# Down weights laid out with four neighbouring rows per partition, and gate and up read in every fourth column

### Which function is being tuned?

```python
D_EXPERT = D_MODEL // 2          # 512 hidden features; D_MODEL is 1024
def expert_block(args):
    xblk, e = args
    return (jax.nn.silu(xblk @ w_gate[e]) * (xblk @ w_up[e])) @ w_down[e]
# w_gate, w_up: (32, 1024, 512); w_down: (32, 512, 1024)
```

### What does the change do?

Down is loaded like gate and up: partition p holds rows 4p to 4p+3, one run of 16 KB. Contraction step f of the down product then needs hidden features 4p+f on partition p. So gate and up are multiplied with their columns taken in steps of four: block f of the result holds columns f, f+4, f+8 and so on. The number and the sizes of the matrix products stay, and the down product and the transposes are untouched; the moving operand of gate and up is read in steps of 16 bytes where it was read in a run.

```diff
@@ load_expert, the same in load_ahead
-                    src = w[bass.ds(e, 1), :, :].rearrange(("o (p k) n -> p (o k) n", "o (k p) n -> p (o k) n")[j == 2], p=P)
+                    src = w[bass.ds(e, 1), :, :].rearrange("o (p k) n -> p (o k) n", p=P)
@@ gate_up
+                per_tile = FT // pc.tiles
                 for k in range(KT):
+                    weights = e_gu[it.p][:, :, k, :].rearrange("p m (i f) -> p m f i", f=FT)
                     for c in range(pc.tiles):
-                        out = psum[2 + pc.bank][c * pc.size:(c + 1) * pc.size, 0:2 * pc.ff].rearrange("p (m n) -> p m n", m=2)
-                        last = mm(out, rows[:, k, :], e_gu[it.p][:, :, k, c * pc.ff:(c + 1) * pc.ff],
+                        out = psum[2 + pc.bank][c * pc.size:(c + 1) * pc.size, 0:2 * pc.ff].rearrange("p (m f i) -> p m f i", m=2, f=per_tile)
+                        last = mm(out, rows[:, k, :], weights[:, :, c * per_tile:(c + 1) * per_tile, :],
                                   start=(k == 0), stop=(k == KT - 1))
```

More of the change, by code:

```diff
@@ L567, in load_ahead @@
                 dst = e_gu[p][:, j] if j < 2 else e_down[p]
-                sp.dma_start(dst, w[p].rearrange(("(p k) n -> p k n", "(k p) n -> p k n")[j == 2], p=P)).then_inc(e_in[p][j], 16)
+                sp.dma_start(dst, w[p].rearrange("(p k) n -> p k n", p=P)).then_inc(e_in[p][j], 16)
             n_dense = len(stream)
```

### What does the profiler show before the change?

One profiled execution on the slowest core, in us unless ns is written; L12 is line 12 of the kernel. 1 busy time (PEld: TensorE's weight loads), 2 busy tenths in 40 slices (PEclk: granted clock), 3 DMA queues, 4 the chain that ended last, 5 costly groups with the idle time before them and its releaser, 6 DMA issues.

```text
span 1628.9 us, 17192 instructions
## 1 busy us (share of the span) xinstructions
PE 1431.7 (88%) x6530; PEld 727.9 (45%) x6530; DVE 659.3 (40%) x1202; ACT 357.1 (22%) x778; POOL 111.0 (7%) x228
## 2 busy tenths in 40 slices
PE   4999999889999999999899989968997868879784
PEld 2544443555455534674554456433443323334341
DVE  5665101985257423331479955152211111111125
ACT  2443102662221143440410055010000000000001
POOL 3000000010100000000300000022000000000002
PEclk9999999999999999999999989979999979889897
DMA  9762323400167624002243221347999999999994
GB/s 343 269 215 90 103 103 121 105 1 1 53 221 232 195 84 146 1 1 104 96 137 104 103 104 67 141 168 261 414 415 416 411 413 415 414 416 420 417 404 181
DMA packets 100716, 338.15 MB, mean 208 GB/s; under 512 B 13629, under 2 KB 19566, under 8 KB 92057
## 3 DMA queue, kind: packets, MB, share of 16 engines
q1 hardware_dynamic: 83040, 307.24, 49.0%
q10 hardware_dynamic: 11848, 16.04, 2.8%
q0 software_dynamic: 5744, 13.74, 2.8%
HBM read 323.65 MB, written 17.24 MB: 209 GB/s over the span
## 4 chain that ended last, share of the span: by engine, by line
PE 67%; DMA 16%; DVE 12%; ACT 2%; issue 2%; SPq 1%; POOL 0%; DVEq 0%; ACTq 0%; POOLq 0%
PE bank L681 15%; DMA slots<-in_w_exp_up 12%; PE score_banks L673 11%; PE score_banks L1062 10%; PE score_banks L681 9%; DVE bufD L2116 5%; PE bank L1072 4%; PE bank L657 4%; PE bank L915 2%; PE score_banks L851 2%; PE score_banks L908 2%; DMA slots<-in_ada_w 2%; PE bank L855 2%; DVE bufD L1777 1%; PE score_banks L911 1%
## 5 line engine op out<-in xcount | busy, mean ns | idle before, releaser
L681 PE MATMUL bank<-slots 128*128 128x512 f32 x608 | 265.1, 594 | 4.4 <-ACTq L1272 2.5
L673 PE MATMUL score_banks<-slots 128*128 128x512 f32 (+1 forms) x584 | 247.5, 583 | 11.4 <-ACTq L1198 6.1
L1062 PE MATMUL score_banks<-slots,norm_row 128*64 128x512 f32 (+1 forms) x768 | 173.8, 624 | 44.0 <-DMA slots<-in_w_exp_up 39.3
L681 PEld LDWEIGHTS bank<-slots 128*128 128x128 f32 x608 | 114.0, 190 | 146.3 <-issue 143.0
L673 PEld LDWEIGHTS score_banks<-slots 128*128 128x128 f32 x584 | 113.5, 197 | 138.5 <-issue 128.7
L681 PE MATMUL score_banks<-slots 128*128 128x512 f32 (+1 forms) x384 | 157.3, 570 | 0.6 <-PE bank L681 0.3
L2216 DVE TENSOR_TENSOR mix<-probsT,score_banks 128x256 f32<-128x256 f32 (+1 forms) x39 | 14.4, 369 | 298.1 <-ACT probsT L1464 297.9
L1062 PEld LDWEIGHTS score_banks<-slots,norm_row 128*64 128x64 f32 (+1 forms) x768 | 60.7, 146 | 151.5 <-issue 151.1
L1072 PE MATMUL bank<-slots,mix 128*64 128x512 f32 (+1 forms) x864 | 116.5, 484 | 11.8 <-issue 10.0
L681 PEld LDWEIGHTS score_banks<-slots 128*128 128x128 f32 x384 | 74.5, 200 | 77.7 <-issue 77.7
L1464 ACT ACTIVATE probsT<-score_banks 128x256 f32<-128x256 f32 (+1 forms) x39 | 13.4, 343 | 426.4 <-PE score_banks L1062 426.4
(11 more groups left out here) (319 smaller groups left out, 1527.7 us busy)
## 6 DMA issues: line engine op xcount, KB each, us to landing
slots<-in_w_exp_down SPq DMA_DIRECT2D x32, 2048.0 KB, 35.4
slots<-in_w_exp_gate SPq DMA_DIRECT2D x32, 2048.0 KB, 29.2
slots<-in_w_exp_up SPq DMA_DIRECT2D x32, 2048.0 KB, 31.4
slots<-in_w_in SPq DMA_DIRECT2D x16, 2048.0 KB, 8.6
slots<-in_w_mod SPq DMA_DIRECT2D x24, 1024.0 KB, 5.1
slots<-in_ada_w SPq DMA_DIRECT2D x18, 1024.0 KB, 7.4
slots<-in_w_out SPq DMA_DIRECT2D x6, 2048.0 KB, 7.9
slots<-in_ada_w SPq DMA_DIRECT2D x3, 2048.0 KB, 20.4
```

The source lines that it names most:

```text
L673: last = mm(bank[:, cols], w[:, k, lo:lo + P], src[:, k, cols], start=(k == 0), stop=(k == kts - 1))
L681: last = mm(bank[:, 0:cols], src[:, k, t * P:(t + 1) * P], rhs(k), start=(k == 0), stop=(k == kts - 1))
L1062: last = mm(out, rows[:, k, :], e_gu[it.p][:, :, k, c * pc.ff:(c + 1) * pc.ff], start=(k == 0), stop=(k == KT - 1))
```

### How fast was the old version?

| | |
|---|---|
| median of 3 runs | 1627.28 us (1626.31 to 1631.76) |
| profiled execution | 1630.65 us, span 1628.9 us |
| mean granted TensorE clock | 0.946 |
| TensorE busy over the span | 1431.7 us (88%) |
| stretch 1446 to 1506 us | PE busy 50.20 of 60 us, clock 0.89, DMA share 1.02, 417 GB/s |
| stretch 1240 to 1320 us | 33.11 MB in all; the SyncE queue: 4032 packets, 31.10 MB, 94.4% of 16 engines |

### What did the forecast say?

The prediction took DMA to bound the expert stage; 0.5 to 0.9 us saved on down for each of 29 experts made 14 to 26 us. With free strides and 16 us gained it forecast 1611 us, range 1597 to 1642.

### Did it help?

New time over old: 1.0923, so slower.

The changed kernel takes 1780.53 us (median of 6 runs, 1775.54 to 1781.51) where the kernel before takes 1628.34: a ratio of 1.0923, 95% interval 1.0910 to 1.0937. It is 152 us slower. The profiled execution took 1781.51 us, with a span of 1779.7 us and a mean granted clock of 0.968.

The account below looks back on a forecast made before the run.

Parts of the forecast that it names:

- reading gate and up in every fourth column costs nothing: Gate and up products: the strided moving operand should add no time, as strided transpose loads took 0.12 us against 0.10.
- the slower side: Whole kernel: the outcome that the change makes it slower by over 0.3%, chance 0.24.
- forecast's strongest rival: Gate and up products take twice as long, TensorE 78 us per cycle against 65, kernel near 1715 us; slower outcomes 0.24.
- DMA set the pace: Expert stage, about 1120 to 1580 us: DMA is the bound, share near 1.02 at 411 to 420 GB/s.
- TensorE had room: Cycle of four experts: 65 us less 3.6 still exceeds TensorE's 51 to 54 us.
- gain from longer runs: Loads of down: 16 KB runs save 0.5 to 0.9 us per expert, 14 to 26 us over 29 experts.
- likeliest case: Whole kernel: strides are free and 16 us are gained, giving 1611 us.
- The forecast's second estimate: Loads of down, from packet counts in the steady stretch: down takes 5.5 us, a gain of 0.9 us per expert.

### Why was the prediction wrong?

**The direction was wrong, and one step decided it: that reading gate and up in every fourth column costs nothing.** The kernel took 1780.5 us where 1611 had been forecast. With the strided operand alone, and down loaded as before, it took 1779.4 us. So the stride is the main cause, and all of the loss. The 64 gate and up products of a 128-row expert went from 13.73 us to 28.84 at the same granted clock of 1.00.

**Why the step failed.** It rested on the weight loads of two kinds of transposes: those that read their stationary operand in steps of 32 bytes took 0.12 us each, those without a step 0.10. That was an observation about another operand. TensorE's moving operand behaves otherwise: with steps of 8 bytes 32 products took 7.20 us, with 16 bytes 14.40, with 32 bytes 14.69, and with none 6.87. The cost is a cliff between 8 and 16 bytes; steps between these were not tried. The prediction did say that no row had a strided moving operand, but gave the slower side only 0.24. The Trainium skill, on the page "Advanced Engine Details and Errata", section "SBUF Cachelines", states lines of 16 bytes and that at least two hits on a line are needed to hide the latency; the measured cliff agrees: two fp32 columns per 16 bytes run at 1.05 of the time of unit steps, one column at 2.10. The page "SBUF — State Buffer" of the Trainium skill, in the section on Door 1, says of the same lines that fp32 can be strided by 4 for free; the runs here contradict that for a moving operand, and the measurement decides: a step of 4 fp32 values doubled the time.

**The mechanism of the forecast's strongest rival was right and its size too small.** It said that gate and up would take twice as long and that a cycle of four experts would go from 65 to 78 us of TensorE, giving 1715 us (by its own terms 1718: seven cycles of 13 on 1627). The doubling came (2.10). The cycle became 81.4 us on average over five. What it had wrong is that it took all seven cycles as paced by DMA at 65 us. From the first gate and up product to the second set of 64, at the start of the experts, TensorE had hardly any spare time: the last cycle of that stretch took 51.8 us before and 80.2 after, and the whole stretch grew by 50 us. Five cycles then added 78.5 us (16 each, not 13), and the remaining products 26.

**The forecast said that DMA set the pace and that TensorE had room. Both were right of the kernel before, but the room was finite.** Gate and up became 210.7 us busier, and 65.2 us of earlier idle time ahead of them took up part of it. After that TensorE set the end: its busy time from 1240 to 1320 us is 78.25 of 80 us after, 61.57 before, while the DMA rate fell from 414 to 335 GB/s.

**The gain from longer runs had the right sign and was mis-sized.** 14 to 26 us were forecast, 16 in the likeliest case; with the runs of 16 KB alone the kernel was 5.2 us faster (0.9968, interval 0.9947 to 0.9988), 0.18 us per expert over 29 experts and not 0.5. The forecast had compared down in short runs with gate in long ones, read one after the other in the trace before at about 408 and 450 GB/s, and the difference did not carry over. The 450 was read too high: its ten slices of 0.5 us from 1021 us hold 2.27 MB, more than gate's 2.10. To the end of the load, the two slices behind them included (229 and 33 GB/s), 2.40 MB moved, and 104 of the 232 packets were under 8 KB, so part of it was still down's. Another reason shows in the trace of the kernel with the runs of 16 KB alone, in which down's 2.1 MB at 1102 to 1109 us are in long packets. Slices of 0.375 us, from 1100 to 1115 us:

```profile
GB/s 0 6 0 0 6 0 131 568 0 0 0 131 481 393 306 612 306 437 440 352 525 439 396 47 47 0 0 0 0 0 0 1 8 12 25 13 6 32 31 3
```

Peaks of 612 stand next to slices of 306: with 16 KB per packet the bytes of a packet fall into one slice, and a mean over a few slices can read too high. The queue's packet time for these 2.1 MB was 41.8% of 16 engines over 15 us, against 39.3% for the short runs in the same window before: no faster at all on its own. In the steady stream, the rate went from 414 to 419 GB/s. The forecast's second estimate, 0.9 us per expert from the number of packets, took its 0.58 us per long packet from the same 450 GB/s (4.65 us x 16 engines / 128 packets), so it was no independent check.

**In the changed kernel the gain was worth nothing**, because DMA no longer set the pace: 1779.4 us with short runs, 1780.5 with long ones.

### What carries over to other kernels?

A layout that makes a DMA's runs longer moves the stride to whoever reads the tile; cost that reader before the load, in its own operand role: here TensorE's stationary operand told nothing about its moving one. For fp32 keep the moving operand's inner step at 8 bytes or less: interleaving pairs of columns, with two runs of 8 KB per partition, kept nearly all of the small DMA gain (1624.7 against 1623.6 us) and still computes what the reference does, while every fourth column cost 9%. And read transfer rates from long stretches, or from time in the whole kernel; in slices shorter than a microsecond long packets come in lumps.

### What did the runs show of the hardware that was not expected?

- The moving operand's cliff is much the same for two column tiles side by side (128x512, 13.73 to 28.84 us for 64) and for four (128x256, 3.63 to 7.39 us for 64): factors of 2.10 and 2.04. Four streams at once were not hurt more than two.
- Above the factor of 2 there is a small cost: 4.9% at 8 bytes (7.20 for 6.87), 14.40 for 2 x 6.87 = 13.74 at 16 bytes, 14.69 at 32. What it comes from stays open. The number of separate column sequences of a 128x512 product also changes (2, 4, 4 and 8 for steps of 4, 8, 16 and 32 bytes), but it isn't that alone: a 128x256 product has 2 of them both with unit steps and with 8 bytes, and 64 of these went from 3.63 to 3.79 us.
- The clock that TensorE got was lower where it waited for DMA. In the kernel before it waited 7.35 us for a load; from 1398 to 1404 us, right behind that, the granted clock was 0.52, near the lower of its two levels (1.2 and 2.4 GHz), then 1.00 to 1415 us, and the 64 products took 16.55 us and not 13.73. Over the whole stretch from 1236 to 1536 us it was 0.89, with the engine busy 237 of 300 us; in the changed kernel, with hardly a gap, it was 1.00 from 1240 to 1400 us. So the slower kernel had the better clock.
- The mean time of one product on the profile's page understates the loss: 624 and 1042 ns give 1.67. The clock is not all of it, since at a granted clock of 1.00 the means of the 128x512 products, 592 ns (1146 to 1176 us before) and 1080 (1170 to 1210 us after), still give only 1.82. Products side by side overlap, so one's duration is not its share of the time; the time of all 64 gives 2.10.
